# Sixteen weight slabs of a modulation, transposed for VectorE

## What was changed

The sixteen later slabs are laid out with outputs on partitions: a slab holds two blocks of 128 outputs, each with its 1024 weights along the free axis. The vector `c` is loaded as a row repeated on all partitions (`c_row`, 128x1024, 512 KB), and ScalarE takes its SiLU behind the first two projection tiles. VectorE then forms each column of 128 outputs by one pass that multiplies, adds up, starts from the bias and writes the column of `mod1`. All sixteen slabs are VectorE's; TensorE's four slabs, the twelve side sums, the fold, ScalarE's copy and VectorE's addition of the bias for this batch are gone. Slabs 10 and 11 now come before the rotation, and 12 to 15 stand where 10 and 11 stood.

```diff
-        GATE_FILL = [[("ada1", 8)], [], [("ada1", 21)], [("ada1", 22)], [], [], [], [("ada1", 23)]]
-        SIDE = list(range(9, 21))
-        SIDE_SUMS = {1: range(0, 4), 2: range(4, 6), 3: range(6, 8), 5: range(8, 10), 6: range(10, 12)}
+        SIDE = list(range(8, 24))
...
             def gate_tiles(s):
                 t_tiles(f"gt{s}", ("in", 8 + s), 2, [1, 2], 256)
-                for f in GATE_FILL[s]:
-                    ada_slab(*f)
-                for i in SIDE_SUMS.get(s, ()):
-                    side_sum(i)
...
+                    act.dma_start(c_row, crow_d).then_inc(S("vec_in"), 16)
...
+                if s == 0:
+                    act.wait_ge(S("vec_in"), 32)
+                    a.activation(c_row, c_row, ACT.Silu).then_inc(S("silu_c"), 1)
...
             def weigh_slab(i):
                 n = side_slabs[i]
                 dve.wait_ge(slab_in[slot_of[n]], 16 * loads[n])
-                w = ring[:, slot_of[n], :].rearrange("p (k c) -> p k c", k=8)
-                at = side_sums[:, i, :]
-                link(v.tensor_scalar(at, w[:, 0, :], silc[:, 0, 15:16], None, ALU.mult))
-                for k in range(1, KT):
-                    last = v.scalar_tensor_tensor(out=at, in0=w[:, k, :], scalar=silc[:, k, 15:16], in1=at, op0=ALU.mult, op1=ALU.add)
-                    if k < KT - 1:
-                        link(last)
-                last.then_inc(S("ada_side"), 1)
-
-            dve.wait_ge(S("silu_c"), 1)
+                for t in range(2):
+                    j = 2 * SIDE[i] + t
+                    n_before = 2 * i + t
+                    if i < 12:
+                        at = t
+                        if n_before >= 2:
+                            dve.wait_ge(S("ada_side"), n_before - 1)
+                    else:
+                        at = 1
+                        dve.wait_ge(S("ada_side"), n_before)
+                    v.tensor_tensor_reduce(out=products[:, at, :], in0=ring[:, slot_of[n], 1024 * t:1024 * t + 1024], in1=c_row, scale=1.0,
+                                                  scalar=vv("b_ada", j, j + 1), op0=ALU.mult, op1=ALU.add, accum_out=mod1[:, j:j + 1]).then_inc(S("ada_side"), 1)
+
+            dve.wait_ge(S("silu_c"), 2)
...
+            for i in (10, 11):
+                weigh_slab(i)
+
             def normalise(kind, h, nk):
...
-            for i in (10, 11):
+            for i in (12, 13, 14, 15):
                 weigh_slab(i)
...
             maxima(0)
-            ada(1)
             maxima(1)
```

More of the change, by code:

```diff
@@ L146, with build @@
 V_EARLY, C_EARLY = V_AT["g1"][1], C_AT["bones"][1]
-def build(nc, x_d, ctx_d, consts_d, consts2_d, vecs_d, pos_d, rpb_d, spat_d, router_d, slabs_d, exp_d, out_d):
+def build(nc, x_d, ctx_d, consts_d, consts2_d, vecs_d, pos_d, rpb_d, spat_d, router_d, crow_d, slabs_d, exp_d, out_d):
     with ExitStack() as ctx:
@@ L169, in build @@
         silc2 = conds[:, 8 * 47:8 * 47 + 8 * 54].rearrange("p (a b) -> p a b", a=8)
-        one_row = sb("one_row", [P, 47])
         quarters = sb("quarters", [P, 256])
@@ L210, in build @@
         angles = ar(3072, 5 * 256, 5, 256)
-        side_sums = ar(5120, 3072, 12, 256)
+        products = ar(6144, 1024).bitcast(BF16).rearrange("p (a b) -> p a b", a=2)
+        c_row = ar(7168, 1024)
         merged = qm
@@ L514, in turned_at @@
             return pT[:, h % 2, 512 * (h % 4 // 2):512 * (h % 4 // 2) + 512]
-        GATE_FILL = [[("ada1", 8)], [], [("ada1", 21)], [("ada1", 22)], [], [], [], [("ada1", 23)]]
-        SIDE = list(range(9, 21))
-        SIDE_SUMS = {1: range(0, 4), 2: range(4, 6), 3: range(6, 8), 5: range(8, 10), 6: range(10, 12)}
+        SIDE = list(range(8, 24))
         side_slabs = []
-        ADA_BATCHES = {1: ("ada1", 8, 16), 2: ("ada2", 0, 12), 3: ("ada2", 12, 12)}
+        ADA_BATCHES = {2: ("ada2", 0, 12), 3: ("ada2", 12, 12)}
         FIRST_BATCHES = [("first", i) for i in range(4)]
@@ L602, in leave_to_vector @@
                 n = new_slab(("ada1", SIDE[i]))
-                ends(n, ("ada_side", i + 1))
+                ends(n, ("ada_side", 2 * i + 2))
                 side_slabs.append(n)
[L606 to L612, removed]
             def ada_fold(batch, b=7):
@@ L752, in early_attention @@
                 scores(0)
-                ada_fold(1, 3)
                 scores(1)
@@ L882, in _ @@
             leave_to_vector(8)
+            leave_to_vector(9)
             pe.wait_ge(S("sq_ql"), 2)
@@ L892, in gate_tiles @@
                 t_tiles(f"gt{s}", ("in", 8 + s), 2, [1, 2], 256)
-                for f in GATE_FILL[s]:
-                    ada_slab(*f)
-                for i in SIDE_SUMS.get(s, ()):
-                    side_sum(i)
-            pe.wait_ge(S("constants_set"), 7)
             gate_tiles(0)
-            leave_to_vector(9)
+            leave_to_vector(10)
             pe.wait_ge(S("qln"), 2)
@@ L912, in _ @@
             ends(n, ("uq", 3))
+            leave_to_vector(11)
             pe.wait_ge(S("kvn"), 1)
@@ L924, in _ @@
             ends(n, ("uv", 1))
-            leave_to_vector(10)
+            leave_to_vector(12)
             gate_tiles(1)
-            leave_to_vector(11)
-            for s in (2, 3, 4):
-                gate_tiles(s)
+            leave_to_vector(13)
+            gate_tiles(2)
+            leave_to_vector(14)
+            gate_tiles(3)
+            leave_to_vector(15)
+            gate_tiles(4)
             def key_sums(g):
@@ L969, in _ @@
             ends(gate_slab[5], ("gt5", 1))
-            for i in SIDE_SUMS[5]:
-                side_sum(i)
             query_sums(1)
@@ L980, in _ @@
             ends(gate_slab[6], ("gt6", 1))
-            for i in SIDE_SUMS[6]:
-                side_sum(i)
             gate_tiles(7)
@@ L1711, in _ @@
             g.memset(last_ms[:, 2:3], EPS).then_inc(S("constants_set"), 1)
-            g.memset(one_row[:, 0:15], 0.0).then_inc(S("constants_set"), 1)
-            g.memset(one_row[:, 16:47], 0.0).then_inc(S("constants_set"), 1)
-            g.memset(one_row[:, 15:16], 1.0).then_inc(S("constants_set"), 1)
             pool.wait_ge(S("const_in"), 48)
@@ L1813, in ada_quarters @@
                 full(act, (batch, "quarters"))
-                before = dict(zip(FIRST_BATCHES[1:] + [1, 2, 3], FIRST_BATCHES + [1, 2])).get(batch)
+                before = dict(zip(FIRST_BATCHES[1:] + [2, 3], FIRST_BATCHES + [2])).get(batch)
                 if before:
@@ L1915, in _ @@
             root(1, pT[:, :, :].rearrange("p a b -> p (a b)"), "mk", 2048, 96)
+            act.wait_ge(S("ada_side"), 2 * len(SIDE))
             gate_tiles(5)
@@ L1924, in _ @@
             gate_tiles(7)
-            ada_quarters(1)
             def exponents(kind, i):
@@ L2209, in ada @@
                 which, lo, count = ADA_BATCHES[batch]
[L2210 to L2220, removed]
+                for t in range(2):
+                    m = mod2[:, 2 * lo:2 * lo + 2 * count, :].rearrange("p (a b) c -> p a b c", b=2)[:, :, t, :]
+                    b = vv("b2", 2 * lo + t, 2 * lo + t + 1)
+                    last = v.tensor_tensor(m, bc(o[:, 32 * t:32 * t + 32], [2, count], [1, 2]),
+                                           bc(b, [2, count], [0, 2]), ALU.add)
+                emptied(last, (batch, "columns"))
             def mean(tag, name, side=0, at=None):
@@ L2434, in _ @@
             ada(2)
-            done(dve, (1, "columns"))
+            dve.wait_ge(S("ada_side"), 2 * len(SIDE))
             for d in range(8):
@@ L3105, with by_output @@
     oc = x["w_out_c_2"][0].reshape(16, 64, 1024)[order].reshape(1024, 1024)
-    part = dict(ada1=slab8(x["w_ada"][0]), ada2=np.concatenate([slab8(x["ada_w_2"][0]), slab8(x["ada_w_2"][1])]),
+    def by_output(w):
+        return w.reshape(D, -1, 2, P).transpose(1, 3, 2, 0).reshape(-1, P, SLAB)
+    ada = x["w_ada"][0]
+    part = dict(ada1=np.concatenate([slab8(ada[:, :2048]), by_output(ada[:, 2048:])]), ada2=np.concatenate([slab8(x["ada_w_2"][0]), slab8(x["ada_w_2"][1])]),
                 uq=np.pad(x["w_uq"][0].reshape(2, P, 768).transpose(1, 0, 2).reshape(1, P, 1536), ((0, 0), (0, 0), (0, 512))),
@@ L3125 @@
         spatial=x["spatial_w_2"][0].transpose(2, 0, 1), router=x["w_router"][0].reshape(8, P, E).transpose(1, 0, 2),
-        stream=stream, experts=experts)
+        c_row=rows(x["c"][0]), stream=stream, experts=experts)
     arrays = {k: np.ascontiguousarray(v) for k, v in arrays.items()}
@@ L3130 @@
     out = nc.dram_tensor("out", (TT, P, D), F32, kind="ExternalOutput").ap()
-    build(nc, t["x"], t["ctx"], t["consts"], t["consts2"], t["vecs"], t["positions"], t["rpb"], t["spatial"], t["router"], t["stream"], t["experts"], out)
+    build(nc, t["x"], t["ctx"], t["consts"], t["consts2"], t["vecs"], t["positions"], t["rpb"], t["spatial"], t["router"], t["c_row"], t["stream"], t["experts"], out)
     r = run(nc, [arrays], core_ids=[0])
```

## The program it belongs to

```python
mod = jax.nn.silu(c) @ w_ada[l] + b_ada[l]          # (1, 1024) @ (1024, 6144)
shift1, scale1, gate1, shift2, scale2, gate2 = jnp.split(mod[:, None, :], 6, axis=-1)
h = rms_norm(x, g_norm1[l]) * (1.0 + scale1) + shift1
proj = h @ w_in[l]                                  # queries, keys, values, latents, gates
...
x = x + gate1 * (merged @ w_out[l])
h2 = rms_norm(x, g_norm2[l]) * (1.0 + scale2) + shift2
```

## The kernel as it stood

| what | value |
|---|---|
| time, median of 3 (lowest to highest) | 1076.94 us (1074.66 to 1077.72) |
| profiled execution: time / span | 1077.64 us / 1075.8 us |
| busy share PE / DVE / ACT / POOL | 97% / 41% / 26% / 14% |
| PE busy, 54 to 81 and 81 to 108 us | 26.00 and 27.00 of 27 us each |
| DVE busy, the same stretches | 25.39 and 23.69 of 27 us each |
| DVE busy, 121 to 135 us | 13.59 of 14 us |

### One profiled run, no edit

The page is one execution under the profiler, slowest core; times in us unless marked ns, Lnnn a source line. Parts: engine busy times, 40 slices in busy tenths (PEclk is TensorE's granted clock), DMA queues, the critical chain, the costliest instruction groups (busy, mean ns, idle before and its releaser), DMA issues.

```text
span 1075.8 us, 17063 instructions
## 1 busy us (share of the span) xinstructions
PE 1038.3 (97%) x6752; PEld 727.5 (68%) x6752; DVE 446.1 (41%) x1087; ACT 282.0 (26%) x647; POOL 153.4 (14%) x163
## 2 busy tenths in 40 slices
PE   6999999999999999999979999999979999999998
PEld 4787786688744754656437655665439998998577
DVE  1298977523632223111212113112325743567851
ACT  3124136510421121111311111112323111213851
POOL 0000202013100000000000000001005963292001
PEclk9999999999999999999989999999999999999999
DMA  9999487975699999999999999999999444230001
GB/s 383 351 421 422 171 343 295 421 283 196 228 366 423 375 420 419 422 420 420 421 422 421 404 422 421 422 421 420 421 417 380 146 152 144 95 115 2 1 1 40
DMA packets 49616, 335.19 MB, mean 312 GB/s; under 512 B 5472, under 2 KB 7872, under 8 KB 9984
## 3 DMA queue, kind: packets, MB, share of 16 engines
q1 hardware_dynamic: 46976, 329.01, 75.2%
q10 hardware_dynamic: 2176, 3.37, 1.0%
q0 software_dynamic: 384, 1.70, 0.4%
HBM read 333.02 MB, written 1.05 MB: 311 GB/s over the span
## 4 chain that ended last, share of the span: by engine, by line
PE 89%; DMA 5%; DVE 4%; issue 1%; ACT 1%; SPq 0%; DVEq 0%; ACTq 0%
PE bank L1295 14%; PE bank L1456 11%; PE bank L1338 7%; PE bank L1250 5%; DMA ring<-experts 5%; PE bank L668 5%; PE bank L1116 4%; PE bank L1140 3%; PE bank L1183 3%; PE bank L1554 3%; PE bank L1000 3%; PE bank L1016 3%; PE bank L587 3%; PE bank L1607 2%; PE bank L803 2%; PE bank L734 2%
## 5 line engine op out<-in xcount | busy, mean ns | idle before, releaser
L1295 PE MATMUL bank<-ring,arena 128*32 128x512 f32 (+1 forms) x1112 | 176.8, 605 | 9.9 <-DMA ring<-experts 9.9
L1295 PEld LDWEIGHTS bank<-ring,arena 128*32 128x32 f32 (+1 forms) x1112 | 52.4, 121 | 114.3 <-issue 114.2
L1747 POOL TENSOR_TENSOR hT<-hT 128x256 f32<-128x256 f32 x30 | 21.7, 725 | 609.1 <-ACT hT L1828 607.6
L1338 PE MATMUL bank<-ring,conds 128*32 128x512 f32 (+1 forms) x560 | 89.5, 609 | 6.4 <-DMA ring<-experts 3.7
L2706 DVE TENSOR_TENSOR yhalf<-bank,yhalf 128x512 fp32r<-128x512 f32 x48 | 33.2, 692 | 82.3 <-ACT yhalf L2044 82.3
L2691 DVE SCALAR_TENSOR_TENSOR conds<-bank,gcol,conds 128x256 f32<-128x256 f32 x24 | 11.6, 484 | 126.7 <-ACT conds L2036 111.1
L1338 PEld LDWEIGHTS bank<-ring,conds 128*32 128x32 f32 (+1 forms) x560 | 27.6, 121 | 50.5 <-issue 44.8
L2003 ACT ACTIVATE arena<-bank,mod 128x256 f32<-128x256 f32 x96 | 40.3, 472 | 77.4 <-PE bank L1116 77.2
L1116 PE MATMUL bank<-picked,halves 128*128 128x256 f32 x384 | 57.2, 292 | 0.4 <-ACT arena L2003 0.4
L2455 DVE SCALAR_TENSOR_TENSOR resid<-bank,mod,resid 128x256 f32<-128x256 f32 x40 | 18.8, 483 | 89.2 <-PE bank L1183 25.4
L1116 PEld LDWEIGHTS bank<-picked,halves 128*128 128x128 f32 x384 | 48.5, 188 | 10.1 <-issue 9.1
(11 more groups left out here) (473 smaller groups left out, 1838.2 us busy)
## 6 DMA issues: line engine op xcount, KB each, us to landing
ring<-experts SPq DMA_DIRECT2D x187, 1024.0 KB, 13.4
ring<-stream SPq DMA_DIRECT2D x118, 1024.0 KB, 12.0
ring<-experts SPq DMA_DIRECT2D x8, 512.0 KB, 9.7
resid<-x SPq DMA_DIRECT2D x1, 1024.0 KB, 5.4
resid<-ctx ACTq DMA_DIRECT2D x1, 1024.0 KB, 10.1
keys_room<-experts SPq DMA_DIRECT2D x1, 1024.0 KB, 7.1
arena<-stream SPq DMA_DIRECT2D x1, 1024.0 KB, 7.9
hT<-stream SPq DMA_DIRECT2D x1, 1024.0 KB, 7.7
```

What stands on the lines that cost most here:

```text
L1295: mm = mmul(o[at:at + n_slots, :], xg_of(m, kk)[:, at:at + n_slots], w[g][:, k, :], start=(kk == 0), stop=(kk == KT - 1))
L1338: mm = mmul(o[at:at + n_slots, :], aT[:, f, at:at + n_slots], w[g][:, 2 * c + f, :], start=(f == 0), stop=(f == 1))
```

## Timing with the edit

About level: a run takes 0.19% more time than it did.

The changed kernel took 1078.13 us (median of 20 executions, 1076.75 to 1079.68), the kernel before 1076.14 us (20 executions, 1074.66 to 1077.72): ratio 1.0019, 95% interval 1.0012 to 1.0026. It is slower by some 2 us, although TensorE has 92 matmuls fewer (6660 after 6752) and is busy for 4.5 us less.

A forecast was written before the change was run, and what follows sets the result against it. TensorE was taken as full from 54 to 170 us, with VectorE full too. Removed work and waiting nearly cancel, about -0.5 us by the first scores; a clock dip might add 1 to 2 us: 1077.5 us expected, range 1072 to 1082.

The forecast's parts named there:

- a time within 0.3%: Whole kernel: time nearly unchanged, chance 0.5, against 0.2 for faster and 0.3 for slower.
- The term for the clock: Behind TensorE's new stand at the key sums: a dip in granted clock like an earlier 0.68 would cost 1 to 2 us.
- some 7 us: TensorE from 54 to 170 us: work removed with four slabs, twelve side sums and a fold of an estimated 0.4 us.
- one early microsecond: TensorE at 62.40 us: its 0.99 us idle should go, as VectorE's visit to a slab gets shorter.
- work taken off a full TensorE would turn into waiting for VectorE: Before the third key sum: removed work becomes TensorE waiting; key sums end about 1.8 us later, first scores about -0.5 us.
- The price of a pass: VectorE's new pass over 1024 elements: estimated 1.2 us, 1.3 us with the accumulator read, so 2.65 us a slab.
- The eight slabs behind the latents: VectorE behind the sums of the latents: eight slabs taking 21.2 us, where today four take 15.8 us.
- VectorE at the first key mean: VectorE's arrival at the first key mean: near 145 to 146 us instead of 141.8 us.
- TensorE's stand: TensorE before the third key sum, which needs the first one's bank: a wait of 6 to 7 us.
- a fold of 0.4 us: TensorE's removed fold: an estimated 0.4 us, counted in the some 2.5 us of removed work behind the stand.
- the rest follows the attention's end: Behind the first scores: the remaining kernel shifts with the end of the attention; no separate size given.

## Looking back

### Why the prediction was right, and where its sizes were off

**The forecast and the outcome.** The forecast was 1077.5 us, 0.6 us above the 1076.94 us known then, with a time within 0.3% as the likeliest case; measured were 1078.13 us, 2.0 us (0.19%) above the kernel before. The mechanism held. The term for the clock was too small, and some smaller errors partly cancelled.

**The main cause.** The change took work off TensorE, worth 9 us where nothing stands in its way (forecast: some 7 us and one early microsecond), and put VectorE's last four slabs ahead of the key means, where they hold it from 133.98 to 144.82 us. TensorE then stands 7.51 us at the third key sum and takes 3.14 us longer for the next two groups of matmuls (3.70 + 4.94 us for 1.88 + 3.62 us), because the granted clock is down to 0.50. In sum, from the two traces: 6.19 us early at the first key sums, 7.51 + 3.14 = 10.65 us lost, some 2.4 us won back on the way to the first scores, which therefore start 2.07 us late. The kernel took 1078.13 us in place of 1076.14 us; that the 2.07 us at the scores are the 2.0 us between the medians is likely and not shown, since these two executions themselves end alike. With only these last passes cut from 1024 to 64 products, and everything else of the change kept, the stand was gone, the clock stayed at 1.00, the scores came 8.98 us ahead of the kernel before and the whole took 1067.14 us. That is what shows the cause.

**That work taken off a full TensorE would turn into waiting for VectorE** was right. The reasoning was that VectorE cannot pass TensorE's sums of the latents, so that weighing the slabs ahead of them faster helps nothing, while behind them it has eight slabs to weigh in place of four. The traces show just this: VectorE went on at these sums at 87.43 us before and at 86.44 us after, having idled 7.92 us in front of them, and the key means, whose first two sums TensorE ended near 136.4 us, were begun at 144.82 us. The Trainium skill, "TensorE: Matmul & The Clock Gate", section "Architectural detail: the array is 16× 32×32, not 1× 128×128", calls VectorE's queue a strict first-in, first-out one. The trace agrees: key means that were ready waited some 8 us behind slabs that stood ahead of them.

**The price of a pass**, forecast as 1.2 us and 1.3 us with the accumulator's read from passes over 256 and 512 elements: 1.28 us measured, with the next pass starting after 1.21 us where two buffers take turns and after 1.33 to 1.44 us in the last four slabs, where each pass waits for the one before it. The eight slabs behind the latents took 4.83 + 4.83 + 10.84 = 20.5 us, forecast 21.2 us.

**VectorE at the first key mean**, forecast near 145 to 146 us: 144.82 us. There is some luck in this. The forecast's terms, 141.8 us, 5.4 us more for the slabs and one microsecond gained, add up to 146.2 us. They left out that VectorE had idled 0.71 us before the first key mean in the kernel before, and the slabs cost 0.7 us less than forecast. **TensorE's stand**, forecast as 6 to 7 us: 7.51 us, since TensorE came there 6.2 us early and not 5.

**The dip of the clock**, sized at 1 to 2 us from a dip after stands of 1.28 and 2.09 us in the trace of before, was the term that was too small: it cost 3.14 us by the lengths of the two groups behind the stand. Filling the stand with matmuls kept the clock at 1.00 and brought the scores 3.81 us forward, about 3.05 us of it by the clock. The Trainium skill, "TensorE: Matmul & The Clock Gate", Part 1, section "What's actually happening", says that the array's clock passes through a gate, at half or full rate, set by how busy the array has lately been. The granted clock of 0.50 from 143 to 149 us, during and behind the stand, and of 1.00 when the stand was filled, agree. The rest of the sum was nearly right: without the 3.14 us the scores would have started 1.07 us early, where -0.5 us was forecast (with a fold of 0.4 us counted in, which in the kernel before starts only at 172.12 us, behind the first scores). With 3.1 us for the dip the forecast's own sum is +2.6 us; the measured difference is +2.0 us.

**That the rest follows the attention's end** held for the large difference (8.98 us at the scores, 9.0 us in the times) and only roughly for small ones. Where the last four slabs stood behind the key means, the scores were 2.09 us ahead of the kernel before, the median only 0.5 us. Where the stand was filled, the scores were 1.74 us ahead of the kernel before and the median 2.0 us above it. And in the two traces of before and after, the 2.07 us at the scores are 3.7 us at the first expert matmuls and nothing behind the last ones (802.77 us in both). Waits for expert weights differed by up to 4 us among the traces (11.0 us after, 13.6 us before, 14.6 us with the slabs behind the key means, as sums of the two groups of expert matmuls), which is as much as the differences in question.

### What to carry to other kernels

When work moves from a full engine to one that runs in order, ask for the last event the second engine must wait for, and add up only what stands in its order behind that event and ahead of the next result that the first engine needs: cheaper work ahead of the event is not worth anything there. Count such a stand as longer than it is: behind the 7.51 us here TensorE's matmuls ran at half clock for a while, which cost 3.14 us more. And a kernel's gain at one place is best read there, from the start of the same instruction in two traces, before the total is asked.

### What was not expected of the hardware

- Sixteen matmuls that nobody reads, 7.07 us of them, brought TensorE to the scores 3.81 us earlier, because it did not restart at half clock; the median time did not fall.
- Behind the experts TensorE waited 4.13 us to issue in two executions of the kernel with those 16 matmuls and 0.92 us in another, with the same times within 0.4 us up to 797 us. The matmuls behind the long wait ran at a lowered clock again, which cost about 1.5 us. The profile names no cause for the wait.
- The granted clock had a second dip between 290 and 300 us (mean 0.83) after the change; the kernel before has 1.00 in the same stretch. The distance at the first expert matmuls grew from 2.1 to 3.7 us there (302.1 us against 298.4 us), and the expert stage took it back. The dip needs no stand at the key sums: with the last passes cut short, where there was no such stand, the same ten matmuls were slow too (2.27 + 1.48 us, against 2.07 + 1.68 us after the change and 1.52 + 1.03 us before). Why it comes stays open.
